# Sample convolution by channels on GpSimd and VectorE in place of turned rows and tap matrices on TensorE

### Which function is being tuned?

```python
def _conformer_conv(glu_in, conv_buf, conv_w, conv_b, ln_g, ln_b, w_conv_out):
    a, gt = jnp.split(glu_in, 2, axis=-1)
    u = a * jax.nn.sigmoid(gt)
    ext = jnp.concatenate([conv_buf.astype(u.dtype), u], axis=1)
    y = lax.conv_general_dilated(ext, conv_w[:, None, :].astype(u.dtype), (1,), 'VALID',
                                 dimension_numbers=('NWC', 'WIO', 'NWC'),
                                 feature_group_count=D_CONV) + conv_b
    y = _standardize(y) * ln_g.astype(jnp.float32) + ln_b.astype(jnp.float32)
    y = jax.nn.silu(y).astype(glu_in.dtype) @ w_conv_out
    return y, ext[:, -(CONV_WIDTH - 1):]
```

### Which lines change?

The stored rows and the taps come from the host laid out by channels, as `sconvc` (128 x 8 x 16 x 30) and `ctaps` (128 x 8 x 31), both float32. The samples' GLU gives its columns by channels (`s_columns`, as for other projections, in place of `s_rows`). The convolution is cut into 16 pieces, each of one chunk of channels and 8 samples. For a piece, eight multiplications write 992 products per partition (32 rows x 31 taps) from SBUF to SBUF, and one reduction on VectorE sums them over the taps. Pieces 0 to 7 are multiplied on GpSimd in the last feed-forward groups of tile 0 (n = 112, 114, ... 126), in one product buffer; pieces 8 to 15 wholly on VectorE, after chunks 0 to 5 of tile 1's convolution. The turning, the small matmuls, ScalarE's copies and the turning back of the result go. The stored rows that shift by four are copied as before; the four new ones leave through an output of their own, laid out by channels.

```diff
+SCONV = [(cc, h) for cc in range(8) for h in range(2)]
+SCONV_EARLY = {112 + 2 * i: i for i in range(8)}
+SCONV_LATE = {0: (8,), 1: (9,), 2: (10,), 3: (11,), 4: (12, 13), 5: (14, 15)}
...
+    prods = [tile("prod%d" % i, [8 * DS, CW], at=at) for i, at in enumerate((acc_at, td_at, td_at + 4096))]
...
-                if u:
-                    s_conv(cc)
...
-                    s_rows(P + (name, j), ("s", name, j), (free, "s", name, j), actS)
+                    s_columns(P + (name, j), ("s", name, j), (free, "s", name, j), actS)
...
-                if u and cc == 0:
-                    s_conv_turn()
...
-                    if j == 0:
-                        s_conv_back()
...
+            def s_conv_sum(i):
+
+                cc, h = SCONV[i]
+                dve.wait_ge(p_conv.s, p_conv.at(i))
+                dve.tensor_reduce(yraw[:, cc, 8 * DS * h:8 * DS * h + 8 * DS], prods[0],
+                                  mybir.AxisListType.X, ALU.add).then_inc(d_out.s, d_out.hit("s", "yr", i))
+
+            def s_conv_rest(i):
+
+                cc, h = SCONV[i]
+                if i >= 10:
+                    dve.wait_ge(d_out.s, d_out.at("s", "yr", i - 2))
+                rows = slice(8 * h, 8 * h + 8)
+                out = prods[1 + i % 2].rearrange("p (s q) j -> p s q j", q=DS)
+                new = uS[:, cc, :].rearrange("p (s q) -> p s q", q=DS)
+                for q in range(DS):
+                    n = 30 - q
+                    dve.tensor_tensor(out[:, :, q, 0:n], extS[:, cc, rows, q:30],
+                                      wS[:, cc, 0:n].unsqueeze(1).broadcast_to([128, 8, n]), ALU.mult)
+                    ins = dve.tensor_tensor(out[:, :, q, n:CW], new[:, rows, 0:q + 1],
+                                            wS[:, cc, n:CW].unsqueeze(1).broadcast_to([128, 8, q + 1]), ALU.mult)
+                ins.then_inc(d_out.s, d_out.hit("s", "prod", i))
+                dve.wait_ge(d_out.s, d_out.at("s", "prod", i))
+                dve.tensor_reduce(yraw[:, cc, 8 * DS * h:8 * DS * h + 8 * DS], prods[1 + i % 2],
+                                  mybir.AxisListType.X, ALU.add).then_inc(d_out.s, d_out.hit("s", "yr", i))
...
+                if u:
+                    for i in SCONV_LATE.get(cc, ()):
+                        s_conv_rest(i)
...
                     if ch == 1 and c:
                         last_norm(c - 1)
+                    if u == 0 and n - 1 in SCONV_EARLY:
+                        s_conv_sum(SCONV_EARLY[n - 1])
...
-        def conv_state(m):
-
-            if m == 0:
+        def s_conv_products(i):
+
+            cc, h = SCONV[i]
+            if i == 0:
                 pool.wait_ge(mm.s, mm.at("p", 0, "dn", 2, 1, NC - 1))
...
+                pool.wait_ge(usld.s, usld.at("all"))
+                pool.wait_ge(extld.s, extld.at("all"))
+            if i:
+                pool.wait_ge(d_out.s, d_out.at("s", "yr", i - 1))
+            rows = slice(8 * h, 8 * h + 8)
+            out = prods[0].rearrange("p (s q) j -> p s q j", q=DS)
+            new = uS[:, cc, :].rearrange("p (s q) -> p s q", q=DS)
+            for q in range(DS):
+                n = 30 - q
+                pool.tensor_tensor(out[:, :, q, 0:n], extS[:, cc, rows, q:30],
+                                   wS[:, cc, 0:n].unsqueeze(1).broadcast_to([128, 8, n]), ALU.mult)
+                ins = pool.tensor_tensor(out[:, :, q, n:CW], new[:, rows, 0:q + 1],
+                                         wS[:, cc, n:CW].unsqueeze(1).broadcast_to([128, 8, q + 1]), ALU.mult)
+            ins.then_inc(p_conv.s, p_conv.hit(i))
...
-                    if u == 0 and n < 121:
-                        conv_state(n - 112)
+                    if u == 0 and n in SCONV_EARLY:
+                        s_conv_products(SCONV_EARLY[n])
...
+                    if n == 112:
+                        sp.wait_ge(stst[0].s, stst[0].at(LAST_HOME[0]))
+                        sp.wait_ge(usst.s, usst.at(1))
+                        sp.dma_start(out=uS, in_=scr_us).then_inc(usld.s, usld.hit("all"))
+                        sp.dma_start(out=wS, in_=ctaps).then_inc(usld.s, usld.hit("all"))
+                        sp.wait_ge(mm.s, mm.at("p", 0, "dn", 2, 1, NC - 1))
+                        sp.dma_start(out=extS, in_=sconvc).then_inc(extld.s, extld.hit("all"))
```

More of the change, by code:

```diff
@@ L33 @@
 EPS = 1e-6
-NCV = 96
+NCV = 120
 NW = 4
@@ L43 @@
 C_EPS = 89
+C_CONV = 96
 IT_R1, IT_QX, IT_XA, IT_CO, IT_OUT, IT_FFN = 8, 16, 32, 48, 64, 72
@@ L141, in program @@
     sconv = din("sconv", [SB, 30, D])
+    sconvc = din("sconvc", [128, 8, SB, 30])
+    ctaps = din("ctaps", [128, 8, CW])
     ck = din("ck", [SB, NMEM, D])
@@ L169, in program @@
     srs = dout("srs", [SB, NH, HD, HD])
-    scs = dout("scs", [SB, 30, D])
+    scs = dout("scs", [SB, 26, D])
+    scn = dout("scn", [128, 8, NS])
     scr_u = nc.dram_tensor("scr_u", [8, 128, PH, NP], BF16, kind="Internal").ap()
-    scr_us = nc.dram_tensor("scr_us", [NS, D], F32, kind="Internal").ap()
+    scr_us = nc.dram_tensor("scr_us", [128, 8, NS], F32, kind="Internal").ap()
     scr_z = nc.dram_tensor("scr_z", [8, 128, PH, NP], BF16, kind="Internal").ap()
@@ L206, in program @@
     maskt = tile("maskt", [NH, 128])
-    extn = tile("extn", [NG, SB], BF16, at=mask_at)
     wtab = tile("wtab", [NG, MT * PH], BF16)
@@ L232, in program @@
     khs = [[tile("khs%d%d" % (k, i), [512], BF16, at=at + 1024 * i) for i in range(2)] for k, at in enumerate((xs_at, mask_at))]
-    yvs = tile("yvs", [NG, SB], at=xs_at)
+    yvs = tile("yvs", [8, NS], at=xs_at)
+    yraw = tile("yraw", [8, NS], at=mask_at)
     zTs = tile("zTs", [8, NS], BF16, at=xs_at + 2048)
-    zS = tile("zS", [NG, SB], BF16, at=xs_at + 3072)
     xin_at = place[0]
@@ L240, in program @@
     gns = tile("gns", [2, NH * NS], at=xin_at + 4096)
-    yqs = tile("yqs", [NG, SB], at=xin_at + 6144)
-    st16 = tile("st16", [8, SB], at=xin_at + 2048)
+    yqs = tile("yqs", [8, NS], at=xin_at + 6144)
+    st64 = tile("st64", [8, NS], at=xin_at + 2048)
     acc_at = place[0]
@@ L264, in program @@
     kvrow = [tile("kvrow%d" % i, [512], at=z_at + 8192 + 2048 * i) for i in range(4)]
+    extS = tile("extS", [8, SB, 30], at=z_at)
     rT0 = tile("rT0", [8, NT], BF16, at=z_at)
-    X9 = tile("X9", [PH, D], BF16, at=z_at)
-    X1 = tile("X1", [PH, D], BF16, at=z_at + 8192)
     r_at = place[0]
@@ L289, in program @@
     Vb = [tile("Vb%d" % i, [2, D], BF16, at=r_at + 8192 + 4096 * i) for i in range(2)]
-    ext = tile("ext", [NG, 8 * SB], BF16, at=td_at)
     xts = tile("xts", [D], at=r_at)
@@ L300, in program @@
     Sbf = tile("Sbf", [8, HD], BF16)
+    uS = tile("uS", [8, NS], at=sbf_at)
+    wS = tile("wS", [8, CW], at=sbf_at + 2048)
     S32s = [tile("S32s%d" % i, [4, HD], at=at) for i, at in enumerate(
@@ L360, in program @@
     usst = counter("sample_u_kept", 16)
-    x9ld = counter("conv_state_cast", 16)
-    x9z = counter("conv_state_padded")
-    x1ld = counter("sample_u_cast", 16)
+    extld = counter("conv_state_loaded", 16)
+    usld = counter("sample_u_loaded", 16)
+    p_conv = counter("sample_conv_products")
     scsst = counter("scs_stored", 16)
@@ L423, in program @@
     NO_OT = (0, 1, 2, 3, 4, 5, 7)
-    OT, XT, CT = 6, 7, 6
+    OT, XT = 6, 7
     K_BANKS = (4, 5, 0, 1, 2, 3, 6, 1)
@@ L667, in samples_at @@
                 s_probs(PROB_AT[it])
[L669 to L704, removed]
         def s_group_norm():
@@ L725, in s_layer_norm @@
             pe.wait_ge(d_out.s, d_out.at("s", "lnsum"))
[L726 to L740, removed]
+            pe.matmul(PS[b][:, 0:2 * NS], ones_f, flat(st64[:, 0:2, :]), start=True, stop=True).then_inc(mm.s, mm.hit(*key))
         pe.wait_ge(const.s, const.at("all"))
@@ L1109, in tensor_program @@
                     s_columns(P + ("s1", j), ("s", "s1", j), (a_out, "s", "s1", j), actS)
-                    pe.wait_ge(a_out.s, a_out.at("s", "zT"))
+                    pe.wait_ge(a_out.s, a_out.at("s", "z"))
                     s_columns(P + ("co", j), ("s", "co", j), (d_out, "s", "co", j), zTs)
@@ L1325, in scalar_program @@
                     s_turned(("s", "h"))
[L1326 to L1334, removed]
                 if u == 0 and cc in (1, 3):
-                    s_gate_row(("s", "gg", cc // 2), AF.Sigmoid, d_out, "s", "ga", cc // 2, rows=NS)
+                    s_gate_row(("s", "gg", cc // 2), AF.Sigmoid, d_out, "s", "ga", cc // 2)
                 if u and cc == 0:
@@ L1419, in scalar_program @@
                         act.wait_ge(d_out.s, d_out.at("s", "lnvar"))
-                        act.activation(st16[:, 4, :], st16[:, 3, :], AF.Ln, bias=col(C_EPS)).then_inc(
+                        act.activation(st64[:, 4, :], st64[:, 3, :], AF.Ln, bias=col(C_EPS)).then_inc(
                             a_out.s, a_out.hit("s", "lnln"))
@@ L1425, in scalar_program @@
                         act.wait_ge(a_out.s, a_out.at("s", "lnln"))
-                        act.activation(st16[:, 4, :], st16[:, 4, :], AF.Exp, scale=-0.5).then_inc(
```

(56 more changed lines are left out.)

17 lines of the change are left out of this document (3 added, 14 removed).

### Where does the old version spend its time?

How to read it: one execution, slowest core, us unless ns; L and a number is a source line. 1 busy time by engine, 2 the same in 40 slices (tenths; PEclk the granted TensorE clock), 3 DMA queues, 4 the chain that set the end, 5 groups by cost and what they waited for, 6 DMA issues and landing times.

```text
span 1549.4 us, 29406 instructions; the slowest of 8 cores (1541.8 to 1549.4 us)
## 1 busy us (share of the span) xinstructions
PE 1449.6 (94%) x9718; PEld 762.7 (49%) x9718; DVE 827.6 (53%) x1474; ACT 637.6 (41%) x1134; POOL 571.9 (37%) x574
## 2 busy tenths in 40 slices
PE   4699989999999989999899899899999999999997
PEld 2355445454644544444444565454555455444443
DVE  3557677575653644444455457765665245433345
ACT  4222557463745444242443212776645124302102
POOL 4666556361254311111126466565615431000002
PEclk9899999999999999999999999999999999999999
DMA  9765795678699999998868564725356275644423
GB/s 197 165 122 106 117 193 89 139 164 162 142 157 209 211 193 184 171 159 160 159 158 177 127 119 70 133 68 75 56 96 125 49 137 78 98 66 71 75 35 116
DMA packets 175097, 198.63 MB, mean 128 GB/s; under 512 B 12078, under 2 KB 156718, under 8 KB 174778
## 3 DMA queue, kind: packets, MB, share of 16 engines
q0 software_dynamic: 96704, 106.31, 48.2%
q1 hardware_dynamic: 78250, 90.45, 19.9%
HBM read 265.68 MB, written 39.31 MB: 197 GB/s over the span
## 4 chain that ended last, share of the span: by engine, by line
PE 71%; DMA 13%; issue 4%; DVE 4%; ACT 4%; POOL 3%; SPq 0%; DVEq 0%; ACTq 0%; POOLq 0%
PE ps L498 59%; DMA srs<-S32s 6%; PE ps L786 3%; DMA wbuf<-w_in 3%; DMA xres<-xp 1%; DMA xin<-xp 1%; DMA scr_u<-uc 1%; PE ps L601 1%; DMA xts<-xsm 1%; PE ps L1043 1%; PE ps L1018 1%; PE ps L932 1%; ACT v_bf L1388 1%; ACT zp L1380 1%; DVE td L1781 1%
## 5 line engine op out<-in xcount | busy, mean ns | idle before, releaser
L498 PE MATMUL ps<-actT,wbuf 128*128 128x512 bf16 x2304 | 520.4, 384 | 14.5 <-DMA wbuf<-w_in 4.6
L498 PEld LDWEIGHTS ps<-actT,wbuf 128*128 128x128 bf16 x2304 | 223.3, 99 | 281.1 <-issue 32.5
L498 PE MATMUL ps<-wbuf,actT 128*128 128x512 bf16 x1536 | 352.9, 380 | 4.0 <-DVE S32s L1694 1.6
L498 PE MATMUL ps<-wbuf,rT 128*128 128x512 bf16 x1024 | 229.7, 382 | 0.2
L498 PEld LDWEIGHTS ps<-wbuf,actT 128*128 128x128 bf16 x1536 | 146.1, 98 | 165.4 <-issue 9.1
L2154 DVE SCALAR_TENSOR_TENSOR rT<-ps,ta 128x512 bf16<-128x512 f32 x128 | 88.3, 691 | 145.8 <-ACT ta L1586 144.5
L1586 ACT ACTIVATE ta<-ps 128x512 f32<-128x512 f32 x128 | 76.3, 597 | 208.1 <-PE ps L498 208.1
L498 PEld LDWEIGHTS ps<-wbuf,rT 128*128 128x128 bf16 x1024 | 98.3, 98 | 117.5 <-issue 6.3
L2294 POOL TENSOR_TENSOR Ab<-wtab,chant 128x1152 bf16<-128x1152 bf16 x64 | 133.5, 2119 | 48.4 <-PE ps L786 42.7
L2174 DVE TENSOR_TENSOR merged<-ps,merged 128x512 f32<-128x512 f32 x128 | 88.1, 690 | 108.5 <-PE ps L498 107.5
L1781 DVE TENSOR_TENSOR td<-ps,cs 128x512 f32<-128x512 f32 x128 | 79.7, 684 | 31.6 <-PE ps L498 18.3
(11 more groups left out here) (255 smaller groups left out, 2011.4 us busy)
## 6 DMA issues: line engine op xcount, KB each, us to landing
wbuf<-w_in POOLq DMA_DIRECT2D x38, 1024.0 KB, 12.8
S32s<-sret SPq DMA_DIRECT2D x32, 512.0 KB, 8.5
srs<-S32s SPq DMA_DIRECT2D x32, 512.0 KB, 6.8
wbuf<-w_up POOLq DMA_DIRECT2D x16, 1024.0 KB, 16.4
wbuf<-w_dn POOLq DMA_DIRECT2D x16, 1024.0 KB, 11.6
Kb<-ck POOLq DMA_DIRECT2D x16, 512.0 KB, 11.8
Vb<-cv POOLq DMA_DIRECT2D x16, 512.0 KB, 11.2
yp<-merged SPq DMA_DIRECT2D x16, 512.0 KB, 2.8
```

The lines of the kernel that those rows point to most:

```text
L498: ins = pe.matmul(out, lhsT(kc), rhs(kc), start=kc == 0, stop=kc == 7)
```

### How long did it take before?

| | before |
|---|---|
| median of 3 runs | 1552.12 us (1550.52 to 1554.95) |
| time of the profiled execution | 1550.92 us |
| span in its profile, slowest core | 1549.4 us |
| TensorE (PE) busy | 1449.6 us (94%) |
| VectorE (DVE) busy | 827.6 us (53%) |
| ScalarE (ACT) busy | 637.6 us (41%) |
| GpSimd (POOL) busy | 571.9 us (37%) |
| chain that ended last | PE 71%, DMA 13%, DVE 4%, issue 4%, ACT 4%, POOL 3% |

### Did it help?

The kernel now needs 1.7% more time.

The changed kernel took 1584.98 us, median of 5 runs (1576.95 to 1600.26), against 1554.60 us of the kernel before in the same comparison. The ratio is 1.0174 (95% interval 1.0122 to 1.0225), or 19 to 35 us more. Some executions of both kernels were disturbed; they are in the medians and ranges here, while every ratio leaves them out. The execution profiled took 1577.35 us, with a span of 1575.4 us on the slowest core, 26.0 us above before.

A forecast was written before the change was run, and what follows sets the result against it. The prediction took TensorE, busy 94% of the span, to bound the kernel. It summed +10 us at the first chunk, +10 in the six chunks after it and -3 later to about +17 us: 1569 us, range 1550 to 1592.

The forecast's parts named there:

- the late cause: Tile 1's convolution: VectorE's SBUF-only products wait for GpSimd's tap matrices and hold up the eviction of the next GLU.
- The late half: Pieces on VectorE in tile 1: 3.5 us each plus waits for GpSimd, about +10 us net over six chunks.
- the early half: Pieces on GpSimd in tile 0's last feed-forward groups: first chunk about 10 us later, in spite of 9.35 us saved.
- four casts that had taken 8.04 us: Evidence for tile 1: casts from SBUF, begun while GpSimd built tap matrices, took 8.04 us and ended as GpSimd did.
- +10 us in the six chunks: Tile 1's chunks with pieces: four some 1 us longer, two 4.4 us; about 13 us, less some 3 at chunks without.
- 6.1 us a piece ... against 28 us of TensorE's work: Early pieces: GpSimd's products, VectorE's reduction and row scaling taken as serial, 49 us for eight against TensorE's 28 us.
- "+10" at the first chunk: Start of tile 1's convolution: about 10 us later than before, in spite of the 9.35 us saved.
- some 25 us: Early pieces: VectorE's last sums come this long after TensorE wanted to go on; the banks absorb about 9 us.
- From the first turning matmul to the prompt's own first chunk pass 9.35 us: Before tile 1's first chunk: time TensorE spends around turning the samples' rows, 0.96 us of it small matmuls, counted as saved.
- the 19 forecast: Whole kernel: us taken from TensorE, from 9.35 us, seven more small-matmul sets (6.7 us) and about 3 us for GLU and turning back.
- That the first tap matrices come late: Before tile 1's first chunk: the first tap matrices, 8.35 us of GpSimd's work, are late as well.
- The other side: Sums and pieces fit VectorE's idle time without delaying evictions; the 19 us are kept, 1534 us; chance of faster 0.14.

### Why was the prediction right, and where its steps missed?

The forecast was 1569 us (1550 to 1592), about 17 us slower; measured were 1584.98 us, and by the undisturbed runs 1.74% more, 19 to 35 us. The direction and the late cause were right. The late half was sized too small, the early half lacked one of its causes, and a saving was counted that was mostly not there. In what follows "the first chunk" is the start of tile 1's convolution, counted from the start of the last 16 feed-forward groups of tile 0. The early pieces are the eight that GpSimd multiplies beside these groups, the late ones the eight on VectorE in tile 1's convolution.

**The main cause of the outcome: VectorE's products, with both inputs in SBUF, are held up while GpSimd builds the tap matrices.** They start just when a chunk ends, as the matrices do. This was forecast from four casts that had taken 8.04 us beside them; the first alone had taken 7.04 us, the others about 0.41 each. The casts read one tensor from SBUF and the products two; that the wait carries over was an inference, and it held. One product of 240 elements took 7.03 us instead of 0.40, and the 64 products of the late pieces 44.3 us instead of 17.7. With one input of these products read from PSUM, and VectorE's work otherwise the same, the ratio to before fell from 1.0174 to 1.0050, which is 19 us. Leaving the late pieces out altogether gave 5 us more, so the late pieces cost 24 us in all. The early pieces cost nearly as much, 21 us (ratio 1.0041 without them), and the removal from TensorE gave 16 us back. The 19, 24 and 21 us are each uncertain by some 8 to 9 us. TensorE's stops have a second price: from 872 to 987 us its granted clock averaged 0.87 of the 2.4 GHz level (0.98 in the convolution before), so part of that time ran at the 1.2 GHz level; after a stop of 4.9 us the 36 matmuls of the last chunk took 7.00 us instead of 4.11.

**The term mis-sized: "+10 us in the six chunks", 13 us of cost less 3 saved.** In the profile the way from the first to the last chunk grew by 20.6 us (82.0 to 102.6); against the kernel with no pieces at all (76.4) the cost was 26.2 us, and 5.6 were saved. The forecast let a piece wait once for the rest of a burst, and put some 1 us on each of the four chunks with one piece. But one such chunk was the dearest: from the third chunk to the fourth passed 24.8 us instead of 11.8. There a burst that followed at once held up four of the piece's other seven products too, for 2.1 to 2.3 us each, and the late piece pushed the next chunk's eviction, for which TensorE waited 11.9 us. About 6.6 us came back behind the convolution (+35.9 us at the last chunk, +29.3 at the last rotation), where TensorE's waits were 11.5 us before and 4.2 us after.

**The missed term: the load of the stored rows.** The step for the early pieces, "6.1 us a piece ... against 28 us of TensorE's work", had the right reason for one of two causes: GpSimd's products, and the roots that it takes for VectorE's row scalings, come slower than TensorE's groups (a piece every 5.6 us against 3.5 us for two groups), and VectorE waits in the middle of its evictions. It had no term for the 2 MB of rows that the first product needs. Their load can only begin as the last groups begin; GpSimd waited 9.3 us for it, VectorE 8.5 us for GpSimd, and TensorE 9.9 us for VectorE. Alone, a quarter of the products brought the first chunk from 74.4 to 67.1 us, and products that need not wait for the rows did the same; together they brought it to 56.7 us and the ratio to 1.0043, that of the kernel without early pieces (1.0041). The size came out near by luck. The forecast's "+10" at the first chunk was some 19 us of cost less the 9.35 saved; measured were 17.9 us of cost (74.4 against 56.5 us with no pieces). But of that the pace alone, with no wait for the rows, was 10.4 us (67.1 against 56.7), so it had been priced too high, and the load that was left out filled the gap. Nor does the "some 25 us" by which the sums were to be late follow from 49 us against 28, which is 21.

**The step that failed: "From the first turning matmul to the prompt's own first chunk pass 9.35 us", saved.** Turning ran largely in the shadow of another wait. The prompt's rows go out to memory and come back before their first chunk, and with all pieces left out TensorE waited 6.7 us for them; the first chunk began 2.6 us earlier than before, not 9.35. That is why the first chunk came 15.3 us later than before and not 10. Over the whole kernel the removal was still worth 16 us (ratio 0.9895) of the 19 forecast: 5.6 us came between the first and the last chunk, where the small matmuls are gone, and the rest later, where no run takes it apart.

**That the first tap matrices come late** was true and without effect: the first set was finished at about 861 us, and TensorE waited until 872 us for the prompt's rows.

**The other side**, that the pieces fit into VectorE's idle time, was rejected for the right reason. By its busy time alone (53% before) VectorE had room; what it lacked was room free of GpSimd.

### What carries over to other kernels?

Before work moves from the busiest engine to idle ones, ask for each new operation where its inputs lie and which engine works at that moment: here VectorE with both inputs in SBUF and GpSimd in a burst that reads SBUF hardly worked at the same time, while VectorE's operations with an input in PSUM and its reductions ran on beside it. An engine that empties PSUM in order should never wait in that order for something slower or for a load that can't be early, and moving only one of its waits helps little where the next one hangs on the same queue. What a removed step is worth is seen by what TensorE would wait for next, which was here the prompt's own rows.

### What did the runs show of the hardware that was not expected?

A blocked operation of VectorE did not always get its turn between two operations of GpSimd. One product that came 1.6 us into a running burst took 7.03 us, longer than three of GpSimd's 2.1 us operations, and ended with the burst. In the burst that started while VectorE was at its products, the two engines took turns: four of VectorE's seven products took 2.1 to 2.3 us, and GpSimd's four matrices 8.98 us in place of 8.35. They also took turns in two bursts that were already running for 3.9 us when the products came (the first four products took 0.6, 2.1, 0.4 and 2.1 us, the burst 8.7 us), so a running burst is not by itself what shuts VectorE out. The Trainium skill, page "SBUF — State Buffer", section "Summary: rules for kernel authors", says that the second one to issue "fully blocks until the first finishes"; the measured wait of 7.03 us was longer than any one operation of GpSimd, and here the measurement decides. What makes the difference between the bursts was not tried.

Two equal savings did not add up as such: less work for GpSimd and no wait for the rows each brought the first chunk forward by 7.3 us, and together by 17.7 us. Why the two together gave 3.1 us more than their sum was not tried.
